# The even mixer's output product as three single-pass products, its rows split inside the attention, and high halves first in two products

## The diff under test

The product in `ev_out` of TensorE becomes a `split_mm`, three single-pass products in the place of each float32 one. For that the eight rows of the output weights get high and low halves: ScalarE makes all eight high halves, four of them inside the attention in rounds 4 to 7 and four at its end; GpSimd subtracts four low halves and VectorE the other four. The attention's output is split too: ScalarE now copies the high half of a pair out of the bank (`ev_heads_high`), and VectorE's `ev_out` waits for that and subtracts the low half from the same bank, where it made one copy before. Besides, the first tile of the latent product (`c_product`) and the very first `od_proj` use `high_first`: 16 products with the high half of the tokens, which wait for that half alone, and then 8 with the low half. The latent product moves from banks 4 and 5 to banks 0 and 1.

```diff
+        EV_ROWS = (4, 5, 6, 7, 0, 1, 2, 3)
+        eoH = {k: over(f"ev_out{k}_high", where, at, D) for k, (where, at) in zip(EV_ROWS, EO_HIGH)}
+        eoL = [over(f"ev_out{k}_low", "weight_pool", 8192 + D * k, D) for k in range(KD)]
...
# GpSimd
+            for i, k in enumerate(EV_ROWS[0:4]):
+                g.wait_ge(s["wo_hi"], KD + i + 1)
+                e = L["eo", k // 4]
+                g.tensor_tensor(eoL[k][:, :], pool[:, e.at + D * (k % 4):e.at + D * (k % 4) + D], eoH[k][:, :].bitcast(F32), ALU.subtract)\
+                 .then_inc(s["wo_lo"], 1)
...
# ScalarE
+            def ev_out_high(k):
+
+                e = L["eo", k // 4]
+                high(eoH[k], e, D * (k % 4), e.value, "wo_hi")
+
+            def ev_heads_high(p):
+
+                act.wait_ge(s["pv_ps"], p + 1)
+                act.activation(oT2[0][:, (p + 4) % 8, :], bank[EV_OUT[p % 2]][:, 0:SEQ], ACT.Copy).then_inc(s["o_hi"], 1)
+
             for q in range(U_OD // 2 + 1):
                 for u in (2 * q, 2 * q + 1):
                     if q < U_OD // 2:
                         ev_exp(u)
+                    if u % 2 == 0 and q >= 3:
+                        ev_heads_high(q - 3)
                     if q:
                         ev_turned(u - 2)
+                    if u % 2 and 4 <= q < U_OD // 2 or u % 2 == 0 and q == U_OD // 2:
+                        ev_out_high(EV_ROWS[q - 4])
...
+            ev_heads_high(6)
+            ev_out_high(EV_ROWS[5])
+            ev_heads_high(7)
+            ev_out_high(EV_ROWS[6])
+            ev_out_high(EV_ROWS[7])
             act.wait_ge(s["o_out"], 8)
             mlp_first(0)
...
# VectorE
             def ev_out(p):
 
-                dve.wait_ge(s["pv_ps"], p + 1)
-                dve.tensor_copy(oT[:, (p + 4) % 8, :], bank[EV_OUT[p % 2]][:, 0:SEQ]).then_inc(s["o_out"], 1)
+                dve.wait_ge(s["o_hi"], p + 1)
+                k = (p + 4) % 8
+                low(oT2[1][:, k, :], bank[EV_OUT[p % 2]][:, 0:SEQ], oT2[0][:, k, :], "o_out")
+
+            def ev_out_low(i):
+
+                k = EV_ROWS[i]
+                e = L["eo", k // 4]
+                dve.wait_ge(s["wo_hi"], KD + i + 1)
+                low(eoL[k][:, :], pool[:, e.at + D * (k % 4):e.at + D * (k % 4) + D], eoH[k][:, :], "wo_lo_dve")
...
-            for p in (6, 7):
-                ev_out(p)
+            ev_out_low(4)
+            ev_out(6)
+            ev_out_low(5)
+            ev_out(7)
+            ev_out_low(6)
+            ev_out_low(7)
...
# TensorE
+            def high_first(out_, stage, low0, weights):
+
+                for n, k in enumerate(K_ORDER):
+                    if n % 2 == 0:
+                        pe.wait_ge(s["hT_hi"], RAW_HI[stage] + n // 2 + 1)
+                    for i, w in enumerate(weights(k)):
+                        mm(out_, hT2[0][:, k, 0:P], w, start=(n == 0 and i == 0), stop=False, skip_group_check=True)
+                for n, k in enumerate(K_ORDER):
+                    if n % 2 == 0:
+                        pe.wait_ge(s["hT_lo"], low0 + n // 2 + 1)
+                    ins = mm(out_, hT2[1][:, k, 0:P], weights(k)[0], start=False, stop=(n == KD - 1), skip_group_check=True)
+                return ins
...
# in c_product(0)
+                    pe.wait_ge(s["ev_lo"], 2)
+                    ins = high_first(bank[0][:, 0:416], 3, 4, latent)
...
# in ev_out(t, k0, kn)
-                    e = L["eo", k // 4]
-                    landed_wait(e)
+                    pe.wait_ge(*((s["wo_lo"], 6 + EV_ROWS.index(k) + 1) if k >= 4 else (s["wo_lo_dve"], 2 + EV_ROWS.index(k) - 3)))
                     pe.wait_ge(s["o_out"], (k + 4) % 8 + 1)
                     for b in (2 * t, 2 * t + 1):
-                        ins = mm(bank[b][:, :], oT[:, k, P * t:P * t + P], pv(e)[:, k % 4, 512 * (b % 2):512 * (b % 2) + 512],
-                                 start=(k == 4), stop=(k == 3))
+                        ins = split_mm(bank[b][:, :], both(oT2, lambda x: x[:, k, P * t:P * t + P]),
+                                       both((eoH[k], eoL[k]), lambda x: x[:, 512 * (b % 2):512 * (b % 2) + 512]), k == 4, k == 3)
...
# in od_proj
+                if first:
+                    ins = high_first(bank[0][:, 0:384], 5, 12, lambda k: both(w, lambda x: x[:, k]))
```

More of the change, by code:

```diff
@@ L188, in program @@
         og = view(work, 0, NT, D)
-        oT = view(hTs, 2048, KD, SEQ)
+        oT2 = [view(over(f"ev_heads_{w}", where, at, 2048), 0, KD, SEQ) for w, where, at in (("high", "hT", 2048), ("low", "normed", 0))]
+        EV_ROWS = (4, 5, 6, 7, 0, 1, 2, 3)
+        EO_HIGH = [("weight_pool", 16384), ("weight_pool", 17408), ("hT", 0), ("hT", 1024), ("work", 12288), ("work", 13312), ("work", 14336), ("work", 17472)]
+        eoH = {k: over(f"ev_out{k}_high", where, at, D) for k, (where, at) in zip(EV_ROWS, EO_HIGH)}
+        eoL = [over(f"ev_out{k}_low", "weight_pool", 8192 + D * k, D) for k in range(KD)]
         ogT2 = [view(over(f"mixed_{w}", "work", at, 2048), 0, KD, SEQ) for w, at in (("high", 8192), ("low", 12288))]
@@ L275, in program @@
             gla_hT_hi gla_hT_lo gla_hi gla_lo half_used proj_ps proj_out silu_r gr_ready keT_ps keT_act keT_dve sT_ps sT_ready upd_ps state_ready inter_ps o_ps o_sq o_sum o_std og_ready
-            go_hi go_lo go_lo_dve ogT_ps ogT_hi ogT_lo rows_out rows_in y_half y_square y_gated y_std res_ready
+            wo_hi wo_lo wo_lo_dve ogT_ps ogT_hi ogT_lo rows_out rows_in y_half y_square y_gated y_std res_ready
             hiU_ready loU_ready hiD_ready loD_ready od_hi od_lo hT_hi hT_lo
             ff_ps ff_act ff_mid
-            c_ps c_std c_ready cT_ps cT_act cT_dve kpe_ready qk_ps qk_dve vn_ps vn_act vn_dve
+            c_ps c_std c_ready cT_ps cT_act cT_dve kpe_ready qk_ps qk_dve vn_ps vn_dve
             mk_ps mk_out mv_ps mv_out mq_ps mq_rot mqT_ps mqT_out bias_ready
-            s_ps max_ready prob_ready prob_scaled pT_ps pT_ready pv_ps o_out
+            s_ps max_ready prob_ready prob_scaled pT_ps pT_ready pv_ps o_hi o_out
             oo_hi oo_lo od_ps od_raw od_v rot_ready qkT_ps qkT_out out_ready
@@ L389, in program @@
                               ring=f"w_ffn{i + 3}")
+        plan("ev_out_high", 16384, [(0, (2048,), None)], ("out_used", 4))
         def plan_mlp(l):
@@ L540, in _ @@
             for k in range(6):
-                g.wait_ge(s["go_hi"], k + 1)
+                g.wait_ge(s["wo_hi"], k + 1)
                 e = L["go", k // 4]
                 g.tensor_tensor(goL[k][:, :], pool[:, e.at + D * (k % 4):e.at + D * (k % 4) + D], goH[k][:, :].bitcast(F32), ALU.subtract)\
-                 .then_inc(s["go_lo"], 1)
+                 .then_inc(s["wo_lo"], 1)
             g.dma_start(skew, a["ev_rpb_2"].rearrange("o h r c -> o (h r c)").to_broadcast([GRID, RPB])).then_inc(s["table_copied"], 16)
@@ L741, in gla_out_high @@
             def gla_out_high(k):
-                high(goH[k], L["go", k // 4], D * (k % 4), L["go", k // 4].value, "go_hi")
+                high(goH[k], L["go", k // 4], D * (k % 4), L["go", k // 4].value, "wo_hi")
             act.wait_ge(s["sT_ps"], 4)
@@ L844, in _ @@
                 r = stat[:, NS + 22 + t:NS + 23 + t]
-                chain(act.activation(xn[:, 0, 0:256], bank[4 + t][:, 0:QR], ACT.Square, scale=r, accum_out=stat[:, 40 + t:41 + t]))
-                chain(act.activation(xn[:, 0, 0:128], bank[4 + t][:, QR:QR + KVR], ACT.Square, scale=r, accum_out=stat[:, 42 + t:43 + t]))
+                chain(act.activation(xn[:, 0, 0:256], bank[t][:, 0:QR], ACT.Square, scale=r, accum_out=stat[:, 40 + t:41 + t]))
+                chain(act.activation(xn[:, 0, 0:128], bank[t][:, QR:QR + KVR], ACT.Square, scale=r, accum_out=stat[:, 42 + t:43 + t]))
             act.activation(stat[:, 44:46], stat[:, 40:42], ACT.Sqrt, bias=eps, scale=1.0 / QR).then_inc(s["c_std"], 1)
@@ L907, in _ @@
                         ev_exp(u)
+                    if u % 2 == 0 and q >= 3:
+                        ev_heads_high(q - 3)
                     if q:
                         ev_turned(u - 2)
+                    if u % 2 and 4 <= q < U_OD // 2 or u % 2 == 0 and q == U_OD // 2:
+                        ev_out_high(EV_ROWS[q - 4])
                 if q == 0:
                     act.wait_ge(s["vn_ps"], 2)
-                    act.activation(vN[:, 1, :], bank[7][:, :], ACT.Copy, scale=stat[:, NS + 23:NS + 24]).then_inc(s["vn_act"], 1)
+                    act.activation(vN[:, 1, :], bank[7][:, :], ACT.Copy, scale=stat[:, NS + 23:NS + 24]).then_inc(s["mv_out"], 1)
             def mlp_first(l):
@@ L1341, in _ @@
             for k in (6, 7):
-                dve.wait_ge(s["go_hi"], k + 1)
+                dve.wait_ge(s["wo_hi"], k + 1)
                 e = L["go", 1]
-                low(goL[k][:, :], pool[:, e.at + D * (k - 4):e.at + D * (k - 4) + D], goH[k][:, :], "go_lo_dve")
+                low(goL[k][:, :], pool[:, e.at + D * (k - 4):e.at + D * (k - 4) + D], goH[k][:, :], "wo_lo_dve")
             for b in range(4):
@@ L1469, in _ @@
```

(29 more changed lines are left out.)

## What the kernel has to compute

```python
def even_mixer(xn, w_in, rpb, q_norm, w_uq, kv_norm, w_ukv, w_o, cos_r, sin_r):
    hcat = xn @ w_in                                   # 256 x 1952
    ...
    out_a = neighbourhood_attention(a_qkv[:, :, 0], a_qkv[:, :, 1], a_qkv[:, :, 2], rpb)   # 8 heads of 64
    c_q  = rms_norm_2(hcat[..., o0:o1], q_norm)        # 256 wide
    c_kv = rms_norm_2(hcat[..., o1:o2], kv_norm)       # 128 wide
    k_pe = apply_rope(hcat[..., o2:][:, :, None, :], cos_r, sin_r)
    ...
    out_b = dense_attention(q, k, v, (MLA_NOPE + MLA_ROPE) ** -0.5)                        # 8 heads of 64
    return jnp.concatenate([out_a, out_b], axis=-1) @ w_o                                  # 1024 x 1024

def second_block(x, ...):
    for layer in range(2):
        xn = rms_norm_2(x, norm_mix[layer])
        x = x + (even_mixer(xn, ...) if layer % 2 == 0 else odd_mixer(xn, ...))
        x = x + sq_relu_mlp(rms_norm_2(x, norm_mlp[layer]), mlp_w1[layer], mlp_w2[layer])
    return rms_norm_2(x, norm_final)
```

## The kernel as it stood

| what | value |
|---|---|
| median of 3 runs | 1237.68 us (1237.54 to 1241.94) |
| the profiled execution, its time | 1237.45 us |
| the profiled execution, its span | 1235.6 us |
| TensorE busy | 1179.7 us, 95% of the span |
| VectorE busy | 748.7 us, 61% |
| ScalarE busy | 556.4 us, 45% |
| GpSimd busy | 51.7 us, 4% |
| chain that ended last | TensorE 88%, VectorE 7%, ScalarE 2%, DMA 2%, issue 1% |
| stretch 506 to 536 us (attention of the even layer) | TensorE busy 24.72 us of 30, VectorE 26.84, ScalarE 20.63, GpSimd 0.00 |
| stretch 536 to 545 us (its end) | TensorE busy 9.00 us of 9, VectorE 1.98, ScalarE 2.77 |
| granted TensorE clock, both stretches | 1.00 |

### One profiled run, no edit

One profiled execution on the slowest core, in us unless ns is written; L12 is line 12 of the kernel. 1 busy time (PEld: TensorE's weight loads), 2 busy tenths in 40 slices (PEclk: granted clock), 3 DMA queues, 4 the chain that ended last, 5 costly groups with the idle time before them and its releaser, 6 DMA issues.

```text
span 1235.6 us, 18834 instructions
## 1 busy us (share of the span) xinstructions
PE 1179.7 (95%) x7401; PEld 1020.6 (83%) x7401; DVE 748.7 (61%) x991; ACT 556.4 (45%) x735; POOL 51.7 (4%) x60
## 2 busy tenths in 40 slices
PE   4899998999999989899999999999999999999997
PEld 1577785689999978647999998999999987999996
DVE  1579336374555566664565456777777878654653
ACT  3862242353433363553344245655555556433432
POOL 2000033000000060000000000000000000000000
PEclk9999999999999989999999999999999999999999
DMA  9683472899564560516555643555554424855410
GB/s 315 217 284 131 141 273 40 292 252 282 172 184 154 159 163 1 215 59 216 206 190 184 234 110 103 153 154 153 153 137 127 143 90 159 297 176 204 172 61 35
DMA packets 201056, 209.73 MB, mean 170 GB/s; under 512 B 5819, under 2 KB 166854, under 8 KB 200806
## 3 DMA queue, kind: packets, MB, share of 16 engines
q1 hardware_dynamic: 197536, 201.61, 51.8%
q0 software_dynamic: 1648, 5.03, 1.6%
q10 hardware_dynamic: 1814, 2.30, 0.6%
HBM read 207.86 MB, written 2.01 MB: 170 GB/s over the span
## 4 chain that ended last, share of the span: by engine, by line
PE 88%; DVE 7%; ACT 2%; DMA 2%; issue 1%; ACTq 0%; DVEq 0%
PE bank L1978 23%; PE bank L1979 22%; PE bank L1980 22%; PE bank L2232 2%; PE bank L1825 2%; PE bank L1826 2%; PE bank L1827 2%; PE bank L2361 1%; PE bank L2342 1%; PE bank L2351 1%; PE bank L1776 1%; DMA normed<-in_ctx_dram 1%; PE bank L2332 1%; DMA weight_pool<-in_mod_w_dram 1%; PE bank L1944 1%
## 5 line engine op out<-in xcount | busy, mean ns | idle before, releaser
L1978 PE MATMUL bank<-hT_high,mlp_up_high 128*128 128x256 f32 x512 | 145.2, 284 | 1.1 <-DVE hT_low L1422 1.1
L1979 PE MATMUL bank<-hT_low,mlp_up_high 128*128 128x256 f32 x512 | 144.9, 283 | 0.0
L1980 PE MATMUL bank<-hT_high,mlp_up_low 128*128 128x256 f32 x512 | 144.9, 283 | 0.0
L1978 PE MATMUL bank<-od_w_high,hT_high 128*128 128x384 f32 x384 | 132.7, 346 | 1.7 <-DVE hT_low L1422 1.4
L1980 PE MATMUL bank<-od_w_high,hT_low 128*128 128x384 f32 x384 | 128.7, 335 | 0.0
L1979 PE MATMUL bank<-od_w_low,hT_high 128*128 128x384 f32 x384 | 128.4, 334 | 0.0
L1111 DVE TENSOR_TENSOR mlp_down_low<-weight_pool,mlp_down_high 128x2048 fp32r<-128x2048 f32 x32 | 73.3, 2289 | 59.2 <-ACT mlp_down_high L643 59.2
L1978 PE MATMUL bank<-hT_high,ffn_up_high 128*128 128x256 f32 x352 | 99.7, 283 | 2.9 <-DVE hT_low L1111 2.9
L1978 PEld LDWEIGHTS bank<-hT_high,mlp_up_high 128*128 128x128 f32 x512 | 98.1, 192 | 2.9 <-issue 2.0
L1978 PE MATMUL bank<-mlp_down_high,hidden_high 128*128 128x512 f32 x256 | 99.9, 390 | 0.0
L1979 PE MATMUL bank<-mlp_down_low,hidden_high 128*128 128x512 f32 x256 | 99.9, 390 | 0.0
(11 more groups left out here) (331 smaller groups left out, 2672.9 us busy)
## 6 DMA issues: line engine op xcount, KB each, us to landing
weight_pool<-in_mlp_w_dram SPq DMA_DIRECT2D x64, 1024.0 KB, 7.6
weight_pool<-in_od_w_in_dram SPq DMA_DIRECT2D x72, 512.0 KB, 5.2
weight_pool<-in_mod_w_dram SPq DMA_DIRECT2D x22, 1024.0 KB, 10.9
weight_pool<-in_ffn_w_in_dram SPq DMA_DIRECT2D x44, 512.0 KB, 5.6
weight_pool<-in_gla_w_in_dram SPq DMA_DIRECT2D x12, 1024.0 KB, 6.8
weight_pool<-in_ffn_w_out_dram SPq DMA_DIRECT2D x22, 512.0 KB, 6.2
weight_pool<-in_gla_w_out_dram SPq DMA_DIRECT2D x2, 2048.0 KB, 14.3
weight_pool<-in_ev_w_in_dram SPq DMA_DIRECT2D x4, 1024.0 KB, 6.6
```

Source lines behind the costliest of these rows:

```text
L1978: mm(out_, left[0], right[0], start=start, stop=False, **flag)
L1979: mm(out_, left[0], right[1], start=False, stop=False, **flag)
L1980: return mm(out_, left[1], right[0], start=False, stop=stop, **flag)
```

## Expected

VectorE was taken to bound the attention (busy 26.84 of 30 us), TensorE what follows. Wait 11.6 plus copies and end 1.1, minus product 6.0 and high halves first 2.0, gave +4.7 us: 1242.4 us, likeliest 1242.5, range 1236 to 1249.

## Measured

New time over old: 1.0079, so slower.

The changed kernel takes 1248.35 us (median of 7, 1244.39 to 1249.94), the kernel before 1237.54 us (median of 7, 1235.73 to 1242.24). The ratio is 1.0079, with a 95% interval of 1.0064 to 1.0094: slower by 9.8 us (7.9 to 11.6) of 1237.5. The forecast was 1242.5 us. The profiled execution took 1246.66 us, its span is 1244.9 us.

A forecast was written before the change was run, and what follows sets the result against it.

The forecast's parts named there:

- each product 0.68 us in the place of 0.87 us: Output product: three single passes replace each float32 product; over 32 products 21.8 against 27.8 us, 6.0 us less.
- high halves first: Two products starting with high halves skip the wait for low ones, beginning about 1 us earlier each: 2.0 us less.
- the wait is about 2.35 us a round: Attention rounds 3 to 7: VectorE's output step waits for ScalarE's high half behind the exponentials; 11.6 us more.
- the clock as a risk of some microseconds: Attention: TensorE idles in longer pieces, so a lower granted clock could add some microseconds; the range leans that way.
- the weight copies and the end of the stage: ScalarE's weight copies and the halves made one after the other at the end: about 1.1 us more, an estimate.
- The likeliest case: Whole kernel: 1242.5 us, range 1236 to 1249; the terms sum to +4.7 us.
- the second case: Whole kernel slower by over 0.5%, chance 0.40.

## Looking back

### Why the kernel became slower, and where the prediction held and missed

**The main cause.** The change made the kernel 9.8 us slower because VectorE's output step now waits for a copy by ScalarE that stands behind exponentials, and these wait for TensorE to turn what VectorE has only just scaled. VectorE was the bound inside the attention, so each of five rounds grew, by 13.6 us in all, and the cheaper product gave only 3.6 us of it back. This is shown three ways. The wait alone, put into the kernel before with no other work, made it 12.9 us slower (ratio 1.0104). Moving VectorE's step behind one more scaling, all work of the change kept, brought the changed kernel from 1248.35 to 1236.05 us, and VectorE's waits for the high half from 17.4 to 2.7 us in all. Moving ScalarE's copy ahead of the exponentials, and nothing else, brought it to 1238.98 us.

**Forecast: each product 0.68 us in the place of 0.87 us, 6.0 us less.** Right in size: the trace shows 0.68 us. That it reaches the end once nothing else is in its way was shown: with VectorE's step one scaling later and GpSimd's subtractions cut to 8 columns, the kernel took 1230.91 us, 6.8 us (4.5 to 9.0) under before, of which the high halves first are 1.4 us. In its trace the stretch behind the attention's last rounds was 5.2 us shorter.

**Forecast: the wait is about 2.35 us a round for five rounds, 11.6 us.** Right in kind and place, too small in size: this term measured 13.6 us. VectorE's output step slipped by 1.96, 2.30, 3.66, 2.76 and 2.90 us in rounds 3 to 7. In the first two of them the clock was still at 1.00, and the forecast (2.0 and 2.4 us) held within 0.1 us. In the last three, 9.3 us in the place of 7.2, two things were missing from the chain, which had every step at the durations of the undisturbed trace. The first is the clock: the waits lowered it from 1.00 to between 0.59 and 0.84, the four transposes that turn a head's probabilities then took 1.12 us in the place of 0.60 to 0.66 us, and the eight products ahead of a turn 1.98 us in the place of 1.08. The second is ScalarE's weight copy of 1.04 us, which in these rounds stands just ahead of the exponentials. With zero products that kept TensorE busy in the waits, two of these rounds had their transposes back at 0.66 us and still slipped by 2.66 and 2.67 us. By that the weight copy costs about 0.4 us a round over the 2.30 us of a round without one, and the clock about 1.3 of the 9.3 us; both are estimates. The prediction named the clock as a risk of some microseconds and left it out of the sum.

The wait alone in the kernel before, with no weight copy, gave waits of 2.41, 2.68, 2.95, 2.94 and 3.30 us, the clock lowered from the second on, and lengthened the stretch from the scores to the MLP by 14.0 us.

**Forecast: the weight copies and the end of the stage cost 1.1 us more, an estimate.** Too small. From the turn of head 13 to the MLP the gain was 3.6 us, where the forecast had 6.0 less 1.1, that is 4.9 us. The lower clock is what took it: TensorE had no gap in this stretch, but up to 555 us its granted clock was 0.68, and the stretch took 31.2 us. In the kernel with VectorE's step one scaling later, at a clock of 1.00 and with the same products, it took 29.7 us (542.04 to 571.71), 5.2 us under before. So at full clock the end costs 0.8 us, which together with the weight copies in the rounds (three times 0.4 us) is already more than the term, and the lower clock took 1.6 us more. For the whole stage the forecast was 11.6 + 1.1 - 6.0 = +6.7 us, and 13.6 - 3.6, about +9.9 us, came.

Neither VectorE's sixth wait nor GpSimd added to this. In round 8 VectorE waited 2.99 us once more for the high half (553.02), and its last scaling took 2.04 us beside GpSimd's subtraction:

```profile
552.80 2.38 POOL L571 TENSOR_TENSOR ev_out_low<-weight_pool,ev_out_high 128x1024 fp32r<-128x1024 f32 x1 [5.02 <-ACT ev_out_high L653]
...
553.55 2.04 DVE L1576 TENSOR_SCALAR work<-work,rinv 128x256 f32<-128x256 f32 x2
...
555.61 0.39 PE L2021 MATMUL bank<-ev_out_high,ev_heads_low 128*128 128x512 f32 x1
555.84 0.60 PE L2259 MATMUL bank<-consts,work 128*128 128x128 f32 x4
```

The scaling ended at 555.59 us, and TensorE worked through parts of the output product until it came to the turn at 555.84 us, with no idle time before it. GpSimd was not in the forecast at all; in this kernel that did no harm, which was luck.

**Forecast: high halves first gives 2.0 us.** Alone it gave 1.4 us (0.2 to 2.5). The odd layer's product waited 0.42 us in the place of 1.41, 1.0 us less, as forecast; the latent product's stage gave 0.6 us of its 1.0 in that run's trace.

**The likeliest case.** The forecast was 1242.5 us, range 1236 to 1249, with "within 0.5%" at 0.50 and "slower by over 0.5%" at 0.40. The time, 1248.35 us, is in the range near its upper end, and the second case came. The direction and the mechanism held; the size was 4.9 us and should have been 9.8.

**How the parts add up.** In the stretch from scores to MLP: the wait alone +14.0 us; all of the change without most of the wait and of GpSimd's work, -4.3 us; sum +9.7 us, and the change shows +9.9 us. GpSimd's contention is invisible in the changed kernel: three of its four subtractions fall where VectorE waits or reads a bank, and the fourth where TensorE has other work. With VectorE's step one scaling later it becomes the bound: 1236.05 us with the subtractions, 1230.91 us with them cut to 8 columns, about 5 us. One cost hid the other, and removing only the first one gives back the loss but not the gain. Moving ScalarE's copy ahead of the exponentials instead did not reach this far; there the copy fell behind a weight copy of 1.04 us and VectorE waited 1.59 us a round, in rounds of 6.17 us.

**What stays open.** The whole price of the lower clock. The estimates above give 1.3 us in the rounds and 1.6 us behind them. Keeping TensorE busy with zero products raised the clock to between 0.87 and 1.00 and took only 1.0 us off the stage, since TensorE then waited 1.14 us for VectorE's scaling beside GpSimd; for the whole kernel it was 1245.32 us against 1248.35 us, with overlapping intervals of the ratios. A placement of GpSimd's subtractions that keeps all low halves and gives the full 6.8 us was not looked for.

### What to carry to other kernels

When a step of the bounding engine begins to depend on another engine, look at what stands ahead of the producer in that engine's own order, and whether one of those instructions waits for something that the consumer has just made: such a loop costs its full round trip each time, however small the new work (a copy of 0.36 us cost 2.2 to 3.6 us here). The cure can be on the consumer's side: its step a little later, with independent work between. And before a removed wait is counted as gain, look for what lies under it: measure with the first cost out and the second one still in.

### What the runs showed of the hardware

- Two scalings of VectorE on 128x256 float32 in SBUF took 0.62 us alone and 2.04 to 2.40 us when they began 0.4 to 0.8 us into a GpSimd subtraction of 128x1024 (2.35 to 2.39 us); they ended 0.41 or 0.42 us after it. Begun in its last 0.3 us they took 0.69 to 0.71 us. VectorE instructions that read a bank in the same moments kept their time (0.42 and 0.68 us).
- The granted clock of TensorE went from 1.00 (520 to 525 us) to 0.59 (525 to 530 us), after waits of no more than 2.36 and 2.94 us in two rounds running. With VectorE's step one scaling later it was 1.00 from 515 to 525 us and 0.83 from 525 to 535 us, and there the longest wait of TensorE was 1.82 us.
